# Attention of a two-block transformer kernel: maxima of four heads in a row, weights transposed four steps behind in eight places, products of values behind the scores two groups later

## The chip, the core and the metric

The kernel runs on one core of one Trainium2 chip. The metric is the device time of one execution in microseconds (us). A core has TensorE (PE: matrix products and transpositions, written to PSUM), VectorE (DVE), ScalarE (ACT), GpSimd (POOL) and the DMA queues, here issued by SyncE (SP). Each engine runs its own instructions in order; between engines they wait on semaphores.

## What is computed

Two blocks on 256 tokens of width 1024. The first has two layers; each joins a Fourier branch, a spatial gate and an attention of eight heads, and the change lies in this attention. In layer 0 the queries are 256 context and 256 image tokens, in layer 1 the 256 image tokens alone.

```python
def _attend(q, k, v):
    s = jnp.einsum('bqhd,bkhd->bhqk', q, k).astype(jnp.float32) * (A_QK ** -0.5)
    p = jax.nn.softmax(s, axis=-1).astype(v.dtype)
    return jnp.einsum('bhqk,bkhd->bqhd', p, v)
...
        k_all = jnp.concatenate([ky, kx], axis=1)
        v_all = jnp.concatenate([vy, vx], axis=1)
        ox = _blocked_attention(qx, k_all, v_all) * jax.nn.silu(ax)
        x = x + gate[:, None, :] * (jnp.concatenate([fx, gx, ox], axis=-1) @ w_out[l])
        if l < DEPTH - 1:
            b = y.shape[0]
            oy = _attend(qy, ky, vy).reshape(b, y.shape[1], A_WIDTH) * jax.nn.silu(ay)
            y = y + gate_c * (jnp.concatenate([fy, gy, oy], axis=-1) @ w_out[l])
```

The second block (dilated attention, convolution, feed-forward) is not touched.

## The kernel before

Everything stands in one program for each engine, written out in its order by hand. Weights come by DMA in blocks of 128 x 1024 through four places `raw`; ACT makes the high part `whi` (L1047) and DVE the low part `wlo` (L1539) of each, up to four blocks (ACT) or three (DVE) ahead of PE; products with them are sums of three (L397 to L412).

The attention of a layer works on items i: pairs of a token tile t of 128 queries and a head h, eight heads to a tile. Layer 0 has 32 items; the first 16 (context tiles) see 256 keys, all others 512. Layer 1 has 16 items with 512 keys. Each engine loops over the same steps i.

- PE: at every fourth step `scores` of four heads (L766, L769), into PSUM banks 0 to 3. At step i `turned(i - 3)` transposes the normalized weights of an item (L778; one transposition for each 128 keys). At steps 3, 7, ... two `values` calls multiply values and transposed weights of items i - 7 to i - 4 (L793) into a bank that the token tile holds for its eight heads. Between them stand products that have nothing to do with the softmax: `BESIDE` gives at which step the halves of an agate, ggate or gu product come, and where the spatial gate's product comes (`gws`, L689: step 24 in layer 0, step 11 in layer 1); `BEGUN` gives where the first four k blocks of a w_out product come.
- DVE: at step i the maximum of item i (L1951) and the normalization of item i - 1 (`norm`: reciprocal L1958, multiplication L1960), then gates, low parts, and the spatial gate's PSUM reads (L1800, with L1803). `out_gate` (L1965) takes a finished tile from its bank.
- ACT: at step i the exponential of item i with its sum (L1295), the copy `pt` of the transposed weights of item i - 3 from PSUM (L1302), high parts of the mixed gates (L1286), the output's high part (L1307).

Weights of item i lie in place i % 4 of `Pb` (512 columns each). The maximum of item i has to wait for the exponential of item i - 4, since both use one column. PSUM has eight banks. While the attention runs, all but the scores take their bank from 4 to 7 (`ps.low = 4`), the one used longest ago; whoever takes a bank waits until its last user has been read. Only at the last items banks 0 to 3 serve too. Some matrix records count double in the trace: an f32 product of one instruction can leave two records.

Of the kernel before, what the change touches and what calls it, by code (L numbers as in the profile page):

```python
# [11 lines left out]
ACT = mybir.ActivationFunctionType  # L12
AX = mybir.AxisListType

P = 128
# [189 lines left out]
def geometry(K):  # L205

    G = []
    for l in range(2):
        g = State()
        o = 0  # L210

        def area(n):
            nonlocal o
            a = K.AF[:, o:o + n]
            o += n
            return a

        N = TT if l == 0 else 256
        g.N, g.x0 = N, TT - N
        g.cs = slice(g.x0, TT)  # L220
        g.tiles = list(range(g.x0 // P, 4))
        g.fg = area(2 * N).rearrange("p (k n) -> p k n", k=2)
        g.ug = area(2 * N).rearrange("p (k n) -> p k n", k=2)
        g.ag = area(4 * N).rearrange("p (k n) -> p k n", k=4)
        g.gv = area(1024)
        g.Pb = area(4 * 512)
        g.kr = area(4 * 32)
        g.cqh, g.cql = (K.lat[:, 1024 * i:1024 * i + 2 * N].rearrange("p (k n) -> p k n", k=2) for i in (1, 2))
        tq = area(2 * 768)
        g.stat = area(240 if l == 0 else 288)  # L230
        tq2 = area(1536) if l == 1 else None
        scr2 = area(1536)
        g.V = area(4 * 512).rearrange("p (t n) -> p t n", t=4)
        g.krx, g.krt = area(128), area(128)
        g.Qn = area(1024).rearrange("p (y j n) -> p y j n", y=2, j=4)
        g.Qr = area(512).rearrange("p (y j n) -> p y j n", y=2, j=2)
        area(256)
        g.PT = area(4 * 512)
        ko = o
        g.Kn = area(4 * TT).rearrange("p (j n) -> p j n", j=4)  # L240
        g.Kr = area(2 * TT).rearrange("p (j n) -> p j n", j=2)
        end = o
        o = ko
        g.fi = area(2 * TT).rearrange("p (k n) -> p k n", k=2)
        g.W12 = area(1024).rearrange("p (c k n) -> p c k n", c=2, k=2)
        g.Vf = area(4 * 512).rearrange("p (t n) -> p t n", t=4)
        end = max(o, end)
        assert end <= K.NAF, end
        g.late = K.AF[:, end - 8192:end]
        g.X = [tq, K.wk[:, 0:1536], tq2]  # L250
        parts = [x.rearrange("p (y c) -> p y c", y=2) if x is not None else None for x in g.X]
        g.Xn = [x[:, :, 0:512].rearrange("p y (h d) -> p y h d", h=8) if x is not None else None for x in parts]
        g.Xr = [x[:, :, 512:768].rearrange("p y (h d) -> p y h d", h=8) if x is not None else None for x in parts]
        g.scr = [K.AF[:, ko - 3072:ko - 1536], K.AF[:, ko - 1536:ko], scr2]
        g.st_of = [(48, 96, 112), (144, 160, 176), (192, 208, 224)] if l == 0 else [(144, 0, 0), (160, 0, 0), (176, 0, 0)]
        g.gsq = scr2[:, 0:1024]
        G.append(g)
    g = State()
    o = 0
    g.Q2 = area(3 * 1024).rearrange("p (g j n) -> p g j n", g=3, j=4)  # L260
    g.K2 = area(3 * 1024).rearrange("p (g j n) -> p g j n", g=3, j=4)
    g.V2 = area(2 * 1536).rearrange("p (t g n) -> p t g n", t=2, g=3)
    g.U = area(4 * 286).rearrange("p (m n) -> p m n", m=4)
    g.CV = area(4 * 256).rearrange("p (m n) -> p m n", m=4)
    g.Gt = area(16 * 256).rearrange("p (m n) -> p m n", m=16)
    g.P2 = area(4 * 768)
    g.rot = g.P2
    g.P2T = area(4 * 768)
    g.st2 = area(16)
    g.x3t = K.AF[:, 1024:3072].rearrange("p (t n) -> p t n", t=2)  # L270
    g.l2g, g.l2b = K.AF[:, 3072:4096], K.AF[:, 4096:5120]
    g.yt = K.AF[:, 6144:8192].rearrange("p (t n) -> p t n", t=2)
    assert o <= K.NAF, o
    G.append(g)
    return G
# [24 lines left out]
LATE = (24, 11)  # L300
# [4 lines left out]

def out_step(l, t):

    return max(8 * (t - 2 * l) + 11, LATE[l] + 4 + (t if l == 0 else 0))


def halves(*places):
# [30 lines left out]
def tensor_program(K, e):  # L342
# [244 lines left out]
    def layer(l):  # L587
        g = K.G[l]
# [183 lines left out]
        def turned(i):  # L772
            nk = 2 if items[i][0] < 2 else 4
            key = (l, "pT", i)
            pe.wait_ge(V[l, "p", i], *ps.take(key))
            for j in range(nk):
                o = i % 4 * 512 + j * P
                n = e.transpose(ps.ap(key, P, j * P), g.Pb[:, o:o + P], C("ident"))  # L778
            n.then_inc(*M.up(key))

        def values(i):
# [21 lines left out]
        for i in range(ni + 4):  # L803
            ps.low = 4 if i < ni - 1 else 0
            if i < ni and i % 4 == 0:
                scores(i)
            if 0 <= i - 3 < ni:
                turned(i - 3)
            if i in BESIDE[l]:
                nm, m, a = BESIDE[l][i]  # L810
                if nm == "gws":
                    spatial()
                elif a == 0:
                    half = lin_first((l, nm, m), "w_in", l, (OFF[nm] + P * m, P), 4, xh, xl, N, ht)
                else:
                    lin_rest(half, xh, xl, N, ht, ht)
                    if (nm, m) == ("gu", 1):
                        M.mark(("hread", l))
            if l == 0 and i == 3:
                q_proj(1)  # L820
            if i in BEGUN[l]:
                m = BEGUN[l][i]
                begun.append(lin_first((l, "wout", m), "w_out", l, (P * m, P), 4, xh, xl, N, mt))
            if i >= 7 and i % 4 == 3:
                values(i - 7)
                values(i - 5)
            if l == 0 and i == 7:
                for y in range(2):
                    heads_T("k", 1, 0, y)
            if l == 0 and i in (11, 15):  # L830
                heads_T("q", 1, 1, i // 15)
# [203 lines left out]
def scalar_program(K, e):  # L1035
# [69 lines left out]
    def layer(l):  # L1105
# [184 lines left out]
        def exps(i):  # L1290
            t, h = items[i]
            n = (2 if t < 2 else 4) * P
            z = i % 4
            ac.wait_ge(V[l, "max", i])
            e.activation(g.Pb[:, z * 512:z * 512 + n], ps.ap((l, "s", i), n), ACT.Exp, bias=g.stat[:, 64 + z:65 + z], accum_out=g.stat[:, 68 + z:69 + z]).then_inc(*A.up((l, "exp", i)))  # L1295
            ps.give((l, "s", i), A.now())

        def pt(i):
# [9 lines left out]

        ni = len(items)
        for i in range(ni + 4):  # L1310
            if i < ni and i % 4:
                exps(i)
            if 0 <= i - 3 < ni:
                pt(i - 3)
            if i < ni and i % 4 == 0:
                exps(i)
            if i - 1 in BESIDE[l] and not soon(l, i - 1) and (BESIDE[l][i - 1][2] or BESIDE[l][i - 1][0] == "gws"):
                beside(*BESIDE[l][i - 1][:2])
            if l == 0 and i == 0:
                squares("k", 1, 0, 2, V[l, "gvr"])  # L1320
            if soon(l, i):
                beside(*BESIDE[l][i][:2])
            if l == 0 and i == 7:
                for y in range(2):
                    heads_T("k", 1, 0, y)
            if l == 0 and i in (11, 15):
                heads_T("q", 1, 1, i // 15, M[l, "s", 8 * (i // 15) + 7])
            if i in BESIDE[l] and BESIDE[l][i][0] != "gws":
                highs((l, *BESIDE[l][i][:2]))
            if l == 0 and i == 2:  # L1330
                highs((l, "uq", 1, 1), 0)
            if l == 0 and i == 3:
                q_take(1, 1, M[l, "qT", 0, 1, "r"])
            if l == 0 and i == 4:
                squares("q", 1, 1, 2, V[l, "ksum", 1])
            if 0 <= i - LATE[l] < 4:
                mix_high(i - LATE[l])
            for t in tiles:
                if i == out_step(l, t):
                    out(t)  # L1340
            if i in BEGUN[l]:
                highs((l, "wout", BEGUN[l][i]), 4 - BEGUN[l][i])
# [184 lines left out]
def vector_program(K, e):  # L1527
# [126 lines left out]
    def layer(l):  # L1654
# [298 lines left out]
        def norm(i):  # L1953
            z = i % 4
            sm = g.stat[:, 68 + z:69 + z]
            pb = g.Pb[:, z * 512:z * 512 + (2 if items[i][0] < 2 else 4) * P]
            dv.wait_ge(A[l, "exp", i])
            e.reciprocal(sm, sm).then_inc(*V.up())  # L1958
            dv.wait_ge(V.now())
# [11 lines left out]

        ni = len(items)
        for i in range(ni + 4):
            if i < ni:
                maxes(i)
            if 0 <= i - 1 < ni:
                norm(i - 1)
            if soon(l, i):
                beside(*BESIDE[l][i][:2])
            if i - 1 in BESIDE[l] and not soon(l, i - 1) and BESIDE[l][i - 1][2] and BESIDE[l][i - 1][0] in ("gu", "gws"):  # L1980
# [8 lines left out]
            if l == 0:  # L1989
# [19 lines left out]
                        rope("q", 1, 1, 2, y)  # L2009
                if i in (11, 15):  # L2010
                    heads_T("q", 1, 1, i // 15, M[l, "s", 8 * (i // 15) + 7])
            if 0 <= i - 4 and items[i - 4][1] == 7:
                out_gate(items[i - 4][0])
            if i in BESIDE[l] and BESIDE[l][i][0] != "gws":
                lows((l, *BESIDE[l][i][:2]))
            if 0 <= i - 1 - LATE[l] < 4:
# [628 lines left out]
```

## Time and profile before

| | |
|---|---|
| median of three runs | 882.8 us (882.31 to 886.06) |
| profiled execution | 886.38 us, its span 884.5 us |
| granted TensorE clock, mean | 0.989 of full speed |
| busy share | PE 96%, weight loads 80%, DVE 71%, ACT 51%, POOL 3% |
| attention of layer 0 / layer 1 | about 132 to 252 us / 359 to 416 us of the span |

Busy shares are means over stages. What matters to the total is where PE, busy nearly always, stands idle, and who released it then.

### The profile page before, as it was taken

The numbers are of one execution on the slowest core, as the hardware profiler recorded it, in microseconds if no ns is written. First come the engines' busy times: TensorE is split into PE (matmuls) and PEld (weight loads), VectorE is DVE, ScalarE is ACT, GpSimd is POOL, SyncE is SP. The second block draws the span as 40 slices with busy tenths as digits, with TensorE's granted clock in tenths as the row PEclk, the third lists the DMA queues.
The fourth block names the chain that finished last, engine by engine and source line by source line (L and its number), as shares of the span: only waits on it lengthen the run. The fifth ranks groups of instructions, "written<-read, shape, count | busy, mean of one in ns | idle before, by whom it ended". The sixth has DMA issues, their size and how long they took to land.

```text
span 884.5 us, 13546 instructions
## 1 busy us (share of the span) xinstructions
PE 852.4 (96%) x5432; PEld 705.2 (80%) x5432; DVE 625.5 (71%) x1242; ACT 448.9 (51%) x782; POOL 23.4 (3%) x19
## 2 busy tenths in 40 slices
PE   7999999999899999998999999999999999999996
PEld 4578567766677788777998888988999888888885
DVE  3545766865636779765699999977588765665665
ACT  3353635554623565655544444566554665555552
POOL 0000000000000000000003112000000000000000
PEclk8998999999999999999999999999999999999999
DMA  9775542300263134221565665442366356545551
GB/s 350 302 292 202 212 181 96 97 13 26 95 239 123 41 104 153 97 86 58 172 211 169 198 190 181 151 135 61 106 200 208 117 203 205 188 171 212 179 178 48
DMA packets 40718, 138.27 MB, mean 156 GB/s; under 512 B 4432, under 2 KB 4560, under 8 KB 40400
## 3 DMA queue, kind: packets, MB, share of 16 engines
q1 hardware_dynamic: 40224, 134.41, 44.7%
q10 hardware_dynamic: 432, 3.00, 0.9%
q8 instruction: 43, 0.70, 0.3%
q14 instruction: 19, 0.16, 0.1%
HBM read 136.34 MB, written 1.05 MB: 155 GB/s over the span
## 4 chain that ended last, share of the span: by engine, by line
PE 80%; DVE 11%; ACT 4%; DMA 2%; issue 1%; SPq 0%; POOLq 0%; DVEq 0%; POOL 0%; ACTq 0%
PE ps L425 8%; PE ps L1007 6%; PE ps L380 5%; PE ps L381 5%; PE ps L470 5%; PE ps L472 5%; PE ps L471 5%; PE ps L426 4%; PE ps L385 4%; DVE wlo L1539 2%; PE ps L500 2%; PE ps L793 2%; PE ps L769 2%; PE ps L408 1%; PE ps L409 1%; PE ps L412 1%
## 5 line engine op out<-in xcount | busy, mean ns | idle before, releaser
L1539 DVE TENSOR_TENSOR wlo<-raw,whi 128x1024 fp32r<-128x1024 f32 (+3 forms) x213 | 240.6, 1153 | 26.9 <-ACT whi L1047 26.7
L1047 ACT ACTIVATE whi<-raw 128x1024 fp32r<-128x1024 f32 (+3 forms) x213 | 211.4, 1003 | 92.7 <-DMA raw<-wpack 38.7
L380 PE MATMUL ps<-hx,whi 128*128 128x256 f32 (+1 forms) x384 | 115.5, 301 | 1.1 <-DVE nrm L1580 1.1
L425 PE MATMUL ps<-hx,whi 128*128 128x512 f32 x320 | 113.8, 399 | 0.0
L381 PE MATMUL ps<-hx,whi 128*128 128x256 f32 (+1 forms) x384 | 112.2, 292 | 0.0
L385 PE MATMUL ps<-hx,wlo 128*128 128x256 f32 (+1 forms) x332 | 97.0, 292 | 0.0
L426 PE MATMUL ps<-hx,wlo 128*128 128x256 f32 x320 | 89.8, 281 | 0.0
L380 PEld LDWEIGHTS ps<-hx,whi 128*128 128x128 f32 x384 | 73.5, 191 | 4.6 <-issue 3.1
L381 PEld LDWEIGHTS ps<-hx,whi 128*128 128x128 f32 x384 | 73.5, 191 | 2.0 <-issue 0.7
L470 PE MATMUL ps<-whi,hx 128*128 128x512 f32 (+1 forms) x192 | 72.4, 377 | 0.9 <-DVE lat L1675 0.9
L425 PEld LDWEIGHTS ps<-hx,whi 128*128 128x128 f32 x320 | 60.2, 188 | 14.5
L471 PE MATMUL ps<-wlo,hx 128*128 128x512 f32 (+1 forms) x192 | 71.5, 372 | 0.0
L472 PE MATMUL ps<-whi,hx 128*128 128x512 f32 (+1 forms) x192 | 71.5, 372 | 0.0
L385 PEld LDWEIGHTS ps<-hx,wlo 128*128 128x128 f32 x332 | 63.5, 191 | 1.1
L426 PEld LDWEIGHTS ps<-hx,wlo 128*128 128x128 f32 x320 | 60.5, 189 | 0.7
L2070 DVE SCALAR_TENSOR_TENSOR AF<-AF,cst 128x256 f32<-128x256 f32 x120 | 57.9, 526 | 0.4
L1007 PE MATMUL ps<-whi,hx 128*128 128x512 f32 x176 | 51.2, 392 | 0.0
L1302 ACT ACTIVATE AF<-ps 128x512 f32<-128x512 f32 (+1 forms) x48 | 25.0, 522 | 39.4 <-PE ps L778 30.8
L1295 ACT ACTIVATE AF<-ps,AF 128x512 f32<-128x512 f32 (+1 forms) x48 | 29.5, 616 | 27.5 <-DVE AF L1951 27.1
L470 PEld LDWEIGHTS ps<-whi,hx 128*128 128x128 f32 x192 | 37.2, 194 | 6.6 <-DVE lat L1675 1.1
L472 PEld LDWEIGHTS ps<-whi,hx 128*128 128x128 f32 x192 | 37.2, 194 | 5.6
L471 PEld LDWEIGHTS ps<-wlo,hx 128*128 128x128 f32 x192 | 37.2, 194 | 5.4
(326 smaller groups left out, 1643.9 us busy)
## 6 DMA issues: line engine op xcount, KB each, us to landing
raw<-wpack SPq DMA_DIRECT2D x181, 512.0 KB, 4.0
AF<-wmod SPq DMA_DIRECT2D x48, 512.0 KB, 6.2
raw<-wpack SPq DMA_DIRECT2D x24, 256.0 KB, 3.1
raw<-wpack SPq DMA_DIRECT2D x6, 384.0 KB, 3.3
XT<-xin SPq DMA_DIRECT2D x4, 512.0 KB, 6.8
raw<-wpack SPq DMA_DIRECT2D x4, 432.0 KB, 4.8
cst<-cpack ACTq DMA_DIRECT2D x1, 1349.0 KB, 8.6
AF<-l2rows ACTq DMA_DIRECT2D x1, 1024.0 KB, 6.3
```

Source lines behind the costliest of these rows:

```text
L380: e.matmul(o, wh[:, b], xh(k), start=j == 0, stop=False, skip_group_check=True)
L381: e.matmul(o, wh[:, b], xl(k), start=False, stop=False, skip_group_check=True)
L385: e.matmul(o, wl[:, b], xh(k), start=False, stop=False, skip_group_check=True)
L425: e.matmul(ps.ap(key, 512).rearrange("p (s n) -> p s n", s=2), wh[:, b], K.hx[:, :, k, 0:256], start=k == 0, stop=False, skip_group_check= ...
L426: i = e.matmul(ps.ap(key, 256), wl[:, b], hh[:, k, 0:256], start=False, stop=k == KD - 1, skip_group_check=True)
L470: e.matmul(o, xh(k)[:, ts], wh[:, b], start=k == 0, stop=False, skip_group_check=True)
L471: e.matmul(o, xh(k)[:, ts], wl[:, b], start=False, stop=False, skip_group_check=True)
L472: i = e.matmul(o, xl(k)[:, ts], wh[:, b], start=False, stop=k == KD - 1, skip_group_check=True)
L1007: i = e.matmul(ps.ap(("fd", t), 512, 512 * q), y[:, f % 8, x], w[:, 512 * q:512 * q + 512], start=f == 0 and y is K.fh and w is wh, stop=f ...
L1047: e.activation(W.hi(i), W.raw(i), ACT.Copy).then_inc(*HI.up(j))
L1539: e.tensor_tensor(W.lo(i), W.raw(i), W.hi(i), ALU.subtract).then_inc(*LO.up(j))
L2070: e.scalar_tensor_tensor(out=g.CV[:, m, :], in0=g.U[:, m, j:j + 256], scalar=w, in1=g.CV[:, m, :], op0=ALU.mult, op1=ALU.add).then_inc(*V. ...
```

## The change

The maxima of a group's four heads are taken in a row at the group's first step, and `norm(i)` comes at step i. ACT takes exponentials up to one step earlier and the copies one or two steps later. `turned` goes from three steps behind to four, so that a group transposes the weights of the group before it. For that, weights get eight places `Pw` in place of four (256 columns wide for the first 16 items of layer 0; later four places of `Pb` and four made of `tq`, free by then, and 512 columns `spare`). The products of values of a group move from the end of the next group to right behind the scores of the group after that; only the last group's stay at the end. `out_gate` goes from 11 to 12 steps behind a tile's first item, except at the last tile.

```diff
+        spare = area(512)
...
+        wide = [tq[:, 0:512], tq[:, 512:1024], tq[:, 1024:1536], spare]
+        g.Pw = [g.Pb[:, 256 * (i % 8):256 * (i % 8) + 256] if l == 0 and i < 16 else wide[i % 4] if (i % 8 < 4) == (l == 0) else g.Pb[:, 512 * (i % 4):512 * (i % 4) + 512]
+                for i in range(32)]
...
-    return max(8 * (t - 2 * l) + 11, LATE[l] + 4 + (t if l == 0 else 0))
+    return min(max(8 * (t - 2 * l) + 12, LATE[l] + 4 + (t if l == 0 else 0)), (35, 19)[l])
...
             if i < ni and i % 4 == 0:
                 scores(i)
-            if 0 <= i - 3 < ni:
-                turned(i - 3)
+            if i >= 8 and i % 4 == 0:
+                values(i - 8)
+                values(i - 6)
+            if 0 <= i - 4 < ni:
+                turned(i - 4)
...
-            if i >= 7 and i % 4 == 3:
-                values(i - 7)
-                values(i - 5)
+            if i == ni + 3:
+                values(ni - 4)
+                values(ni - 2)
...
-            ac.wait_ge(V[l, "max", i])
+            ac.wait_ge(V[l, "max", i], M[l, "pT", i - 8] if i >= 8 else None, M[l, "pT", 15] if l == 0 and 20 <= i < 24 else None)
...
-            if i < ni and i % 4:
-                exps(i)
-            if 0 <= i - 3 < ni:
-                pt(i - 3)
-            if i < ni and i % 4 == 0:
-                exps(i)
+            for j in ((i, i + 1), (i + 1,), (i + 1,), ())[i % 4] if i < ni else ():
+                exps(j)
+            for j in ((), (i - 5,), (i - 5,), (i - 5, i - 4))[i % 4]:
+                if j >= 0:
+                    pt(j)
...
+            if i < ni and i % 4 == 0:
+                for j in range(i, i + 4):
+                    maxes(j)
             if i < ni:
-                maxes(i)
-            if 0 <= i - 1 < ni:
-                norm(i - 1)
+                norm(i)
...
-            if 0 <= i - 4 and items[i - 4][1] == 7:
-                out_gate(items[i - 4][0])
+            for t in tiles:
+                if i == min(8 * (t - tiles[0]) + 12, ni + 3):
+                    out_gate(t)
```

PE in layer 0, around the group of heads 24 to 27, which holds the spatial product (scores L766 and L769, transpositions L778, spatial product L689, values L793), before:

```order
540 L793 MATMUL ps<-AF 64x128 x16
541 L766 MATMUL ps<-AF 128x512 x4
542 L769 MATMUL ps<-AF 128x512 x4
543 L778 MATMUL ps<-cst,AF 128x128 x4
544 L689 MATMUL ps<-raw,AF 64x128 x16
545 L778 MATMUL ps<-cst,AF 128x128 x12
546 L793 MATMUL ps<-AF 64x128 x16
547 L766 MATMUL ps<-AF 128x512 x4
```

The same place in the changed kernel (scores L770 and L773, values L796, transpositions L781, spatial product L693):

```order
539 L770 MATMUL ps<-AF 128x512 x4
540 L773 MATMUL ps<-AF 128x512 x4
541 L796 MATMUL ps<-AF 64x128 x16
542 L781 MATMUL ps<-cst,AF 128x128 x4
543 L693 MATMUL ps<-raw,AF 64x128 x16
544 L781 MATMUL ps<-cst,AF 128x128 x12
545 L770 MATMUL ps<-AF 128x512 x4
546 L773 MATMUL ps<-AF 128x512 x4
```

The product of values stands behind the scores and belongs to heads 16 to 19, and the four transpositions are those of heads 20 to 23; before, they were those of heads 21 to 24, and the product behind them used two of them.

DVE in layer 1, from the maximum of head 12 on (maximum L1951, normalization L1958 and L1960, spatial gate L1800 and L1803, low part of the mixed gates L1932), before:

```order
456 L1951 TENSOR_REDUCE AF<-ps 128x1
457 L1958 RECIPROCAL AF<-AF 128x1
458 L1960 TENSOR_SCALAR AF<-AF 128x512
459 L1800 TENSOR_TENSOR wk<-ps,cst 128x256
460 L1803 TENSOR_TENSOR AF<-wk,AF 128x256
461 L1800 TENSOR_TENSOR wk<-ps,cst 128x256
462 L1803 TENSOR_TENSOR AF<-wk,AF 128x256
463 L1932 SCALAR_TENSOR_TENSOR hx<-AF,hx 128x256
464 L1951 TENSOR_REDUCE AF<-ps 128x1
465 L1958 RECIPROCAL AF<-AF 128x1
466 L1960 TENSOR_SCALAR AF<-AF 128x512
467 L1932 SCALAR_TENSOR_TENSOR hx<-AF,hx 128x256
```

The same place in the changed kernel (L1956; L1963 and L1965; L1805 and L1808; L1937; L1970 is `out_gate`, which stood ahead of this group before):

```order
424 L1956 TENSOR_REDUCE AF<-ps 128x1 x4
425 L1963 RECIPROCAL AF<-AF 128x1
426 L1965 TENSOR_SCALAR AF<-AF 128x512
427 L1805 TENSOR_TENSOR wk<-ps,cst 128x256
428 L1808 TENSOR_TENSOR AF<-wk,AF 128x256
429 L1805 TENSOR_TENSOR wk<-ps,cst 128x256
430 L1808 TENSOR_TENSOR AF<-wk,AF 128x256
431 L1970 TENSOR_TENSOR AF<-ps,AF 128x4x128
432 L1937 SCALAR_TENSOR_TENSOR hx<-AF,hx 128x256
433 L1963 RECIPROCAL AF<-AF 128x1
434 L1965 TENSOR_SCALAR AF<-AF 128x512
435 L1937 SCALAR_TENSOR_TENSOR hx<-AF,hx 128x256
```

All four maxima and one normalization now stand ahead of the gate's reads of PSUM; one maximum and one normalization stood there before.

ACT in layer 1, around the exponentials of heads 12 to 15 (exponential L1295, copy of transposed weights L1302, high part of the mixed gates L1286), before:

```order
238 L1286 ACTIVATE hx<-AF 128x256
239 L1302 ACTIVATE AF<-ps 128x512
240 L1295 ACTIVATE AF<-ps,AF 128x512
241 L1286 ACTIVATE hx<-AF 128x256
242 L1295 ACTIVATE AF<-ps,AF 128x512
243 L1302 ACTIVATE AF<-ps 128x512
244 L1286 ACTIVATE hx<-AF 128x256
245 L1295 ACTIVATE AF<-ps,AF 128x512
246 L1302 ACTIVATE AF<-ps 128x512
247 L1286 ACTIVATE hx<-AF 128x256
248 L1295 ACTIVATE AF<-ps,AF 128x512
249 L1302 ACTIVATE AF<-ps 128x512
```

The same place in the changed kernel (L1301, L1308, L1292):

```order
211 L1308 ACTIVATE AF<-ps 128x512 x3
212 L1292 ACTIVATE hx<-AF 128x256
213 L1301 ACTIVATE AF<-ps,AF 128x512 x2
214 L1292 ACTIVATE hx<-AF 128x256
215 L1301 ACTIVATE AF<-ps,AF 128x512
216 L1308 ACTIVATE AF<-ps 128x512
217 L1292 ACTIVATE hx<-AF 128x256
218 L1301 ACTIVATE AF<-ps,AF 128x512
219 L1308 ACTIVATE AF<-ps 128x512
220 L1292 ACTIVATE hx<-AF 128x256
221 L1308 ACTIVATE AF<-ps 128x512 x2
```

Two exponentials now stand ahead of the group's first copy, and two copies stand behind the last one.

## Rows read from the trace of the kernel before

**Rows 1.** The page, busy time of each engine in us (share of the span).

```profile
PE 852.4 (96%) x5432; PEld 705.2 (80%) x5432; DVE 625.5 (71%) x1242; ACT 448.9 (51%) x782; POOL 23.4 (3%) x19
```

**Rows 2.** Stretches: from:to, length, busy PE, PEld, DVE, ACT, POOL, clock, DMA share, GB/s.

```profile
132.40:252.00 119.60, 112.04 (x751) 83.23 (x752) 77.32 (x178) 61.36 (x134) 0.00 (x0) 1.00 0.19 62
252.00:359.00 107.00, 104.33 (x631) 86.80 (x629) 79.08 (x171) 55.94 (x96) 0.00 (x0) 1.00 0.41 140
359.00:416.00 57.00, 51.65 (x445) 40.90 (x446) 38.58 (x83) 30.84 (x65) 0.00 (x0) 0.97 0.24 84
```

**Rows 3.** Waits of PE, first layer, 130 to 252: total us, times, longest.

```profile
PE ps L793 <- ACT AF L1302: 1.7, 1, 1.7
...
PE ps L778 <- DVE wk L1800: 1.3, 2, 0.9
PE ps L778 <- DVE AF L1965: 1.1, 1, 1.1
...
PE ps L678 <- DVE AF L1810: 0.5, 1, 0.5
PE ps L766 <- ACT AF L1295: 0.4, 1, 0.4
PE ps L793 <- ACT AF L1295: 0.3, 1, 0.3
```

**Rows 4.** Waits of PE, second layer, 355 to 416.

```profile
PE ps L766 <- ACT AF L1295: 1.6, 1, 1.6
PE ps L778 <- DVE AF L1960: 1.5, 1, 1.5
```

**Rows 5.** Timeline of PE, first layer: start, us, what, records, [idle before, releaser].

```profile
210.70 1.97 PE L793 MATMUL ps<-AF 128*64 128x128 f32 x32
212.60 1.14 PE L766 MATMUL ps<-AF 32*128 32x512 f32 x8
...
216.18 1.97 PE L689 MATMUL ps<-raw,AF 128*64 128x128 f32 x32
...
225.56 1.14 PE L766 MATMUL ps<-AF 32*128 32x512 f32 x8 [0.41 <-ACT AF L1295]
...
228.55 1.10 PE L778 MATMUL ps<-cst,AF 128*128 128x128 f32 x8
229.40 0.48 PE L397 MATMUL ps<-hx,whi 128*128 128x512 f32 x1
```

**Rows 6.** Timeline of PE, second layer, heads 12 to 15.

```profile
393.47 1.14 PE L766 MATMUL ps<-AF 32*128 32x512 f32 x8
...
401.18 3.68 PE L793 MATMUL ps<-AF 128*64 128x128 f32 x32
```

**Rows 7.** Stretch 402 to 404, columns as in rows 2.

```profile
402.00:404.00 2.00, 2.00 (x22) 1.73 (x20) 1.84 (x5) 1.84 (x5) 0.00 (x0) 0.50 0.00 0
```

**Rows 8.** Timeline of DVE, first layer, spatial group and the next.

```profile
218.38 0.69 DVE L1800 TENSOR_TENSOR wk<-ps,cst 128x512 f32<-128x512 f32 x1
...
219.90 0.69 DVE L1800 TENSOR_TENSOR wk<-ps,cst 128x512 f32<-128x512 f32 x1
...
227.79 0.69 DVE L1951 TENSOR_REDUCE AF<-ps 128x1 f32<-128x512 f32 x1 [1.10 <-PE ps L769]
228.40 0.15 DVE L1958 RECIPROCAL AF<-AF 128x1 f32<-128x1 f32 x1
228.59 0.49 DVE L1960 TENSOR_SCALAR AF<-AF 128x512 f32<-128x512 f32 x1
```

**Rows 9.** ACT, second layer, by line and shape: count, busy us, mean ns, idle before.

```profile
L1295 ACT ACTIVATE AF<-ps,AF 128x512 f32<-128x512 f32 x16 | 11.0, 687 | 7.4 <-DVE AF L1951 7.3
L1302 ACT ACTIVATE AF<-ps 128x512 f32<-128x512 f32 x16 | 9.5, 592 | 13.2 <-PE ps L778 11.1 <-PE ps L793 2.1
...
L1295 ACT ACTIVATION_READ_ACCUMULATOR AF<-ps,AF 128x1 f32 x16 | 3.1, 194 | 0.0
L1286 ACT ACTIVATE hx<-AF 128x256 fp32r<-128x256 f32 x4 | 1.7, 413 | 0.0
```

More of the change, by code:

```diff
@@ L776, in turned @@
             for j in range(nk):
-                o = i % 4 * 512 + j * P
-                n = e.transpose(ps.ap(key, P, j * P), g.Pb[:, o:o + P], C("ident"))
+                n = e.transpose(ps.ap(key, P, j * P), g.Pw[i][:, j * P:(j + 1) * P], C("ident"))
             n.then_inc(*M.up(key))
@@ L1293, in exps @@
             z = i % 4
-            ac.wait_ge(V[l, "max", i])
-            e.activation(g.Pb[:, z * 512:z * 512 + n], ps.ap((l, "s", i), n), ACT.Exp, bias=g.stat[:, 64 + z:65 + z], accum_out=g.stat[:, 68 + z:69 + z]).then_inc(*A.up((l, "exp", i)))
+            ac.wait_ge(V[l, "max", i], M[l, "pT", i - 8] if i >= 8 else None, M[l, "pT", 15] if l == 0 and 20 <= i < 24 else None)
+            e.activation(g.Pw[i][:, 0:n], ps.ap((l, "s", i), n), ACT.Exp, bias=g.stat[:, 64 + z:65 + z], accum_out=g.stat[:, 68 + z:69 + z]).then_inc(*A.up((l, "exp", i)))
             ps.give((l, "s", i), A.now())
@@ L1955, in norm @@
             sm = g.stat[:, 68 + z:69 + z]
-            pb = g.Pb[:, z * 512:z * 512 + (2 if items[i][0] < 2 else 4) * P]
+            pb = g.Pw[i][:, 0:(2 if items[i][0] < 2 else 4) * P]
             dv.wait_ge(A[l, "exp", i])
```

## Prediction

> **What bounds the kernel now.** TensorE (PE) is busy 96% of the span [rows 1], so time can only be won where it stands idle. The table by stretches says where that is: 7.6 us of the 119.6 us of the first layer's attention, 5.4 of 57.0 us in the second layer's, and 2.7 us in the 107 us between them [rows 2]. Next comes PE's chain of waits in the two attentions [rows 3, 4]. Some waits have nothing to do with the softmax (the last head's output going through VectorE and ScalarE to w_out). The others are short, once each, at places where a group of four heads is too short to cover its own chain scores, maximum, exponential, normalization, transposition, copy, product. Both bad places are the groups that hold the spatial-gate product instead of a w_in product. I therefore read these two groups instruction by instruction [rows 5, 6]. What the reader is to see: in the first layer the group from 212.60 to 225.56 takes 12.96 us, though its matrix work is short. In the second, heads 12 to 15 run from 393.47 to 404.86, and the product of values there takes 3.68 us where the same 32 records take 1.97 us elsewhere [rows 5, 6]: the granted clock was 0.50 in that stretch [rows 7], so this is the half level, 1.2 GHz, after PE had been mostly waiting.
>
> **The change, part by part.** No matrix, vector or scalar operation and no DMA is added or removed; only places, waits and order change. I work out the new order with durations of the old rows, as starts, counted from a group's scores. PE: scores of 512 columns 2.99 (225.56 to 228.55), one transposition of four blocks 0.43 (two in 0.85), a whole product of values 1.90 (210.70 to 212.60), the spatial product, like it 32 records of 1.97 busy, also 1.90 [rows 5]. VectorE (DVE): first maximum at 2.23 after the scores' start (225.56, 227.79), each further one 0.60 later, a normalization 0.6 (0.19, then 0.49 that overlaps its neighbour), the two PSUM readers of the spatial gate 1.52 apart [rows 5, 8]. ScalarE (ACT): an exponential 0.69 and its accumulator read 0.19, some 0.67 in step (0.69 and 0.19 overlap), a copy of a transposed head 0.59, some 0.48 in step, a high half of the mixed gates 0.41, some 0.3 in step [rows 9].
>
> *First layer, spatial group (heads 24 to 27).* Content: 2.99 + 4 x 0.43 + 1.90 + 1.90 = 8.5 us, so 12.96 hides 4.5 us of loss. Now the product of heads 16 to 19 stands right behind the scores and the transpositions are those of heads 20 to 23, normalized a group ago; neither waits for the softmax. What is left is PSUM: only four banks serve everything but scores. The four maxima end at 2.23 + 4 x 0.60 = 4.63, a normalization follows to 5.23 and another to 5.85, then the gate reads its first bank at about 6.45 and its second at 6.45 + 1.52 = 7.97, free at 8.7. PE has its third transposition done at 2.99 + 1.90 + 0.43 + 1.90 + 2 x 0.43 = 8.1 and waits 0.6 for that second bank. Loss 4.5 becomes 0.7; **gain 3.8**, less 0.1 since some 0.1 gaps stay.
>
> *First layer, the rest.* The 1.1 us that a transposition waits for the bank of the finished token tile (out_gate) goes: that tile's last product is now issued before four more transpositions, which find other banks, and out_gate has a step more. **Gain 1.1.** The 0.3 us wait of a product for an exponential in the last group goes: **0.3** (the 0.4 us of the scores is in the 4.5 above). The 0.5 us wait of key transpositions for a gate's bank [rows 3] shrinks: those transpositions lose the product of values ahead of them, but ACT no longer has an exponential and a copy in front of the gate: **0.3**. New small waits: with ACT doing two exponentials before its first copy, the half-computed agate and one transposition find their bank 0.1 to 0.2 us late: **loss 0.3**. Together 3.7 + 1.1 + 0.3 + 0.3 - 0.3 = 5.1 us.
>
> *Second layer, first group.* The scores of heads 4 to 7 wait 1.6 us for the exponential of head 3 [rows 4], since DVE put low halves and small factors between the maxima. Four maxima in a row end at 4.63 after the scores start, ACT is done with the exponentials at about 7.1, and PE brings its next scores at about 8.8. **Gain 1.6.**
>
> *Second layer, heads 12 to 15.* Content 2.99 + 4 x 0.43 + 1.90 = 6.6 of 11.39 us: loss 4.8, of which the fallen clock is 3.68 - 1.97 = 1.7. New order: product of heads 4 to 7 at 2.99, transposition at 4.9; the next needs the bank of the first gate read, which DVE now does only behind the four maxima and a normalization, 5.3 to 5.8: 0.5 late; the one after needs the second read, taken as 0.9 later (half the columns of the 1.52): again 0.5 late. The fourth ends at 7.6. Then the product of heads 8 to 11 stands at once behind it, without weight work between, and waits for ACT: starting at 2.95, two exponentials to 4.3, a high half 4.6, exponential 5.3, copy 5.8, high half (waits for the gate) 6.6, exponential 7.3, copy 7.9, high half, copies 8.5 and 9.1. Its two parts wait 0.3 and 0.3. Loss 1.6 in place of 4.8; PE has no stretch as empty as before, so I take the clock to stay at its upper level: **gain 3.2**. Second layer 4.8.
>
> The Trainium skill, page Perfetto Trace Analysis, section Optimization Strategy, says that consistent bubbles can mean there is not enough SBUF or PSUM for the next tile. By that rule eight places of weights in SBUF alone would leave the bubbles before transpositions; the rows agree for those released by L1800, of which I keep some, and not for those released by L1960 or L1302.
>
> **Sum.** 5.1 + 4.8 = 9.9 us. The profiled execution took 886.4 us around its span of 884.5: 876.5. It lies 3.6 us above the median of the runs, 882.8. The half clock (1.7 of the gain) may be absent in the two lower runs, so from the median it is 882.8 - 9.9 = 872.9 to 882.8 - 8.2 = 874.6. I take 874.0. Nothing behind an attention should take it back: the stretch between the two has PE idle for 2.7 of 107 us, with DMA busy 0.41 [rows 2], and its waits hang on work that moves forward with PE.
>
> **Free parts.** The wait of exponentials for transposition i - 8 costs nothing: PE passed it a group earlier. The weights of heads 20 to 23 of layer 0 wait for transposition 15, issued before scores 20. The last product of each layer still has a w_out product (four k blocks) between the last transposition and itself; without this cover it would wait for the copy, about 0.7.
>
> **Rivals.** *A, waits move to banks and copies.* For: four banks, and DVE reads the gate later than now. Against: only the two spatial groups are that short. If each of the other ten groups lost 0.4 us more, 4 us of the gain go: 878. If the clock also fell in one of them, 1.7 more: 879.7.
> *B, the change does not do what it says.* PE's waits go but the time returns behind, at bank, DMA or vector work that was in time only because PE was late, or the wait at heads 8 to 11 grows to what heads 12 to 15 lost: 881 to 883. Against: the idle table between and behind.
> *C, slower.* DVE now makes three further maxima, 1.8 us, before it makes the low halves of the next weights, and PE could stand before each w_in and w_out product. Ten groups have such products: 10 x 1.8 = 18 against 9.9 gained, +8: 891. It decides from 1.4 us per group on. Against: low halves are made up to three blocks ahead, and no wait of PE for L1539 stands in rows 3 or 4; DVE is busy only 77 of 120 us there [rows 2].
> *D, the clock.* If half clock comes at a new place and the old stays, 1.7 us each. The Trainium skill, page TensorE: Matmul & The Clock Gate, section Part 1: The HAM clock gate, says that the array's clock is halved by a monitor when PE has been idle; rows 7 agree, and by this rule fewer gaps leave fewer falls. It is part of A's price.
>
> **How the numbers follow.** Forecast (871 to 878) 0.64, A 0.18, B 0.12, C 0.06. The forecast's own range is 871 (all ten small gaps of 0.1 us go as well, and a low run) to 878. The range reaches into A: 871 to 880. Half a per cent, 4.4 us, is about what a measurement here can tell from none: faster means under 878.4. That is the forecast and most of A's better half: 0.64 + 0.12 = 0.76; same is the rest of A and B, 0.18; slower 0.06.
>
> **What would show it.** In the profile after: waits of the scores for an exponential and of transpositions for a normalization gone in both attentions; the first layer's spatial group about 9.2 us between scores instead of 12.96; a wait of about 0.6 us for L1800's successor left; in the second layer's last group waits of 0.3 to 0.5 us for the gate's bank and for the copies; granted clock 1.00 throughout. Idle time of PE: 7.6 to about 3.5 us in the first, 5.4 to about 3.5 us in the second attention. Wrong it would be by a wait of PE for low halves, by maxima that start late because DVE is still at other work, or by a new half-clock stretch.

## The result and the profile after

The changed kernel takes 871.6 us (median of four, 870.63 to 873.08) against 882.6 us (880.55 to 886.06): a ratio of 0.987, 95% interval 0.9848 to 0.9893 (the ratios on record are not the quotients of the medians and differ from them by up to 0.0013). The forecast was 874.0 us in a range of 871 to 880. Timed once more, beside three of the experiments below, it took 870.9 us against 882.7 (0.9863, 0.9839 to 0.9887); one execution of the kernel before took 1680.5 us there, nearly twice the others, and is not counted. Its profiled execution took 870.63 us, its span 868.7.

The same table of stretches as in [rows 2], with the ends moved to where the attentions now begin and end:

```profile
129.30:242.50 113.20, 110.20 (x749) 82.95 (x749) 76.00 (x178) 59.98 (x134) 0.00 (x0) 1.00 0.19 64
242.50:350.00 107.50, 104.83 (x632) 87.22 (x632) 79.58 (x171) 55.77 (x95) 0.00 (x0) 1.00 0.41 141
350.00:401.50 51.50, 49.22 (x441) 38.89 (x441) 37.60 (x83) 30.46 (x66) 0.00 (x0) 1.00 0.27 93
```

PE is idle 3.0 us in the first attention (7.6 before, about 3.5 forecast) and 2.3 us in the second (5.4 before, about 3.5 forecast). The second had 0.97 of the clock and now has all of it. Between them 2.7 us are idle, as before.

I measure an attention from the start of its first scores to the first product behind its last product of values. Such lengths say more than the difference of the two profiled spans, 15.8 us, which is too large: 3.1 us of it lie before the first scores (132.49 before, 129.37 after), where nothing is changed, and 1.9 us behind the second attention (469.1 and 467.2 us; over all runs here 467.2 to 470.0). Neither is the change's. The 3.1 us are a matter of the clock. In the profile of before it stands at its lower level for parts of 12 to 22 us and again of 82 to 92 us; in that of the changed kernel only for parts of 82 to 88. With neither of the two falls (the second profile of the changed kernel) the first scores start at 126.84 us, with the earlier one alone (the run `e6_tail` below) at 130.13, with the later one alone at 129.37, with both at 132.49.

| from the profiled executions, us | before | after | won | forecast |
|---|---|---|---|---|
| first attention | 118.92 | 113.09 | 5.8 | 5.1 |
| between | 107.64 | 107.59 | 0.1 | 0 |
| second attention | 56.35 | 51.42 | 4.9 | 4.8 |

Together 10.8 us, close to the difference of the medians, 10.9. How close is in part luck: falls of the clock ahead of the attentions move an execution by several us, and for some of the runs below lengths and medians are 2 to 4 us apart.

PE's waits, first attention and then second, answer to [rows 3, 4]:

```profile
PE ps L412 <- ACT hx L1313: 1.5, 1, 1.5
PE ps L666 <- DVE AF L1963: 0.7, 1, 0.7
...
PE ps L781 <- DVE wk L1805: 0.4, 1, 0.4
PE ps L682 <- DVE AF L1815: 0.3, 1, 0.3
...
PE ps L412 <- ACT hx L1313: 1.5, 1, 1.5
PE ps L770 <- ACT AF L1216: 0.6, 1, 0.6
PE ps L781 <- DVE wk L1805: 0.5, 2, 0.3
```

No scores wait for an exponential any more, no transposition for a normalization or for the finished tile's bank (`out_gate`), and no product of values is listed with a copy. What is left of the short groups is the spatial gate's bank (L1805), once in the first attention and twice in the second.

The timeline of PE over the first attention's spatial group answers to [rows 5]:

```profile
204.93 1.14 PE L770 MATMUL ps<-AF 32*128 32x512 f32 x8
206.00 1.99 PE L773 MATMUL ps<-AF 64*128 64x512 f32 x8
207.92 1.97 PE L796 MATMUL ps<-AF 128*64 128x128 f32 x32
209.82 0.66 PE L781 MATMUL ps<-cst,AF 128*128 128x128 f32 x4
210.41 1.97 PE L693 MATMUL ps<-raw,AF 128*64 128x128 f32 x32
212.31 1.09 PE L781 MATMUL ps<-cst,AF 128*128 128x128 f32 x8
213.82 0.66 PE L781 MATMUL ps<-cst,AF 128*128 128x128 f32 x4 [0.42 <-DVE wk L1805]
214.41 1.14 PE L770 MATMUL ps<-AF 32*128 32x512 f32 x8
```

From scores to scores it is 9.48 us, before 12.96, forecast about 9.2. The wait for the gate's second bank is listed with 0.42 us; from start to start it costs 0.66 (212.31 to 213.82, less 0.85 for two transpositions), where 0.6 was forecast. VectorE in the same place: the four maxima are one row of 2.48 us (starts 0.60 apart), two normalizations follow, and the second bank is read from 213.07 to 213.76, after which PE goes on at 213.82.

```profile
207.16 2.48 DVE L1956 TENSOR_REDUCE AF<-ps 128x1 f32<-128x512 f32 x4 [1.44 <-PE ps L773]
...
211.55 0.69 DVE L1805 TENSOR_TENSOR wk<-ps,cst 128x512 f32<-128x512 f32 x1 [0.71 <-PE ps L693]
212.28 0.69 DVE L1808 TENSOR_TENSOR AF<-wk,AF 128x512 f32<-128x512 f32 x1
213.07 0.69 DVE L1805 TENSOR_TENSOR wk<-ps,cst 128x512 f32<-128x512 f32 x1
```

And PE in the second attention, heads 12 to 15, to the next group's first transposition ([rows 6] before):

```profile
380.25 1.14 PE L770 MATMUL ps<-AF 32*128 32x512 f32 x8
...
385.13 0.66 PE L781 MATMUL ps<-cst,AF 128*128 128x128 f32 x4
386.07 0.66 PE L781 MATMUL ps<-cst,AF 128*128 128x128 f32 x4 [0.28 <-DVE wk L1805]
386.99 1.09 PE L781 MATMUL ps<-cst,AF 128*128 128x128 f32 x8 [0.26 <-DVE wk L1805]
388.22 2.28 PE L796 MATMUL ps<-AF 128*64 128x128 f32 x32
390.43 0.66 PE L781 MATMUL ps<-cst,AF 128*128 128x128 f32 x4
```

This group takes 10.2 us, forecast 10.1, and holds one product of values more than the 11.4 us of before. The two transpositions behind the gate's reads start 0.94 and 0.92 us after the ones ahead of them, where one takes 0.43: 0.5 us lost each, as forecast. The product at 388.22 starts 0.4 us later than its two transpositions need and takes 2.28 us in place of 1.97. I read both as waits for copies; the profile lists neither.

### The profile page after: what moved, and what is told of

It reads as the page before. It is cut to its first block, busy times and chain, and to the rows that moved or that the text cites. A ratio compares the mean times of both kernels' runs of the same rounds, so it can differ in the third digit from the quotient of the medians.

```text
span 868.7 us, 13531 instructions
## 1 busy us (share of the span) xinstructions
PE 845.6 (97%) x5432; PEld 701.5 (81%) x5432; DVE 624.5 (72%) x1242; ACT 446.9 (51%) x782; POOL 23.4 (3%) x19
## 4 chain that ended last, share of the span: by engine, by line
PE 83%; DVE 8%; DMA 3%; ACT 3%; issue 1%; SPq 1%; POOLq 0%; DVEq 0%; POOL 0%; ACTq 0%
PE ps L429 9%; PE ps L1013 6%; PE ps L384 5%; PE ps L385 5%; PE ps L474 5%; PE ps L476 5%; PE ps L475 5%; PE ps L430 4%; PE ps L389 4%; PE ps L773 2%; PE ps L781 2%; DMA AF<-wmod 2%; PE ps L796 2%; DVE wlo L1544 2%; PE ps L504 2%; PE ps L401 2%
## 5 line engine op out<-in xcount | busy, mean ns | idle before, releaser
L1301 ACT ACTIVATE AF<-ps,AF 128x512 f32<-128x512 f32 (+1 forms) x48 | 29.2, 613 | 29.0 <-DVE AF L1956 29.0
L2297 DVE TENSOR_TENSOR AF<-AF,ps 128x256 f32<-128x256 f32 x20 | 8.4, 422 | 45.8 <-ACT AF L1514 45.8
```

## The experiments

Every variant was timed beside the kernel before. Four pairs of numbers, one number for each layer, switch the parts: MAXROW the maxima in a row; NORM the normalization at its own step; LAG the eight places, transpositions four steps behind, the order of exponentials and copies, and the later `out_gate`; VAL the products of values behind the scores. All at 1 is the changed kernel, all at 0 the one before. "Lengths" are those of the two attentions in the profile, compared with the table above.

### Each layer alone

```diff
+MAXROW, NORM, LAG, VAL = (1, 0), (1, 0), (1, 0), (1, 0)
```

> The change in layer 0's attention alone, layer 1 as before. Theory (PE's waits of each layer go by themselves, nothing takes them back): 5.8 us under the kernel before, so about 876.7; first attention about 113.1 us long, second about 56.4. Rival (the gain sits in one layer, or the granted clock makes it): under 2 us or over 9 us.

Measured: 876.3 us against 884.1 (0.9913, 0.9896 to 0.9929); first attention 113.13 us, second 56.27.

```diff
+MAXROW, NORM, LAG, VAL = (0, 1), (0, 1), (0, 1), (0, 1)
```

> The change in layer 1's attention alone. Theory: 4.9 us under the kernel before (877.7) where the run before has the half-clock product of values, 3.2 us under it where it has not. Rival (the half clock is the whole of this layer's gain): under 2 us. The sum of this and of layer 0 alone should be the whole, 10.9 us.

Measured: 879.7 us against 884.1 (0.9959, 0.9943 to 0.9975); second attention 51.42 us as in the changed kernel, first 120.58.

Both layers win by themselves, 7.8 and 4.5 us by the medians, 12.3 together against 10.9 and 11.7 of the two measurements of the whole. By lengths it is 5.8 and 4.9. For layer 0 that leaves a miss: the interval of the ratio is a gain of 6.3 to 9.2 us, and the 5.8 us expected lie below it. Where the rest comes from is open. The unchanged first attention of the second run is 1.7 us longer than the 118.92 of before, with the same waits listed, and the stretches say why. First the run with layer 1 changed, then the run with layer 0 changed, columns as in [rows 2]:

```profile
222.00:224.00 2.00, 1.87 (x10) 0.48 (x11) 1.16 (x2) 1.08 (x3) 0.00 (x0) 0.63 0.01 2
224.00:226.00 2.00, 2.00 (x6) 0.97 (x8) 0.06 (x1) 0.00 (x0) 0.00 (x0) 0.52 0.00 0
```

```profile
392.00:394.00 2.00, 1.80 (x12) 1.47 (x14) 1.75 (x6) 1.85 (x7) 0.00 (x0) 0.58 0.03 8
394.00:396.00 2.00, 2.00 (x26) 2.00 (x24) 1.86 (x5) 1.84 (x6) 0.00 (x0) 0.57 0.00 0
```

So a layer in the old order can see its clock fall to 1.2 GHz behind the old spatial group. In layer 1 it did in both profiles of that order, in layer 0 in one of two: here, and not in the profile of before. In neither of the two profiles of the changed kernel does it fall in an attention.

### Only the maxima in a row

```diff
+MAXROW, NORM, LAG, VAL = (1, 1), (0, 0), (0, 0), (0, 0)
```

> Only the four maxima in a row, in both layers; transpositions three steps behind in four places, exponentials, normalizations and products of values where they were. Theory (the short groups need the lag and the moved product, the maxima alone help where the next scores wait): about 4 to 5 us under before, 878: the scores' wait in layer 1 gone (1.6), the spatial group of layer 0 about 11.1 us instead of 12.96, the wait of 1.1 us for out_gate still there. Rival (the lag does it all): 0 to 1 us. Rival (the maxima do it all): 10 us.

Measured: 879.9 us against 884.1 (0.9958, 0.9944 to 0.9972), some 4 us. The first attention is at 115.19 us, the second, 56.11, gains almost nothing. The scores' wait in layer 1 is gone, but in its short group the first bank of the gate is now read behind four maxima, and the next transposition waits 2.2 us for it (0.6 for both banks before):

```profile
PE ps L784 <- DVE wk L1816: 2.2, 1, 2.2
```

The clock also fell again there (0.50 at 392 to 396). The spatial group of layer 0 takes 10.76 us:

```profile
208.23 1.14 PE L773 MATMUL ps<-AF 32*128 32x512 f32 x8
...
214.98 0.66 PE L784 MATMUL ps<-cst,AF 128*128 128x128 f32 x4 [0.62 <-DVE wk L1816]
216.50 0.66 PE L784 MATMUL ps<-cst,AF 128*128 128x128 f32 x4 [0.86 <-DVE wk L1816]
217.09 1.97 PE L799 MATMUL ps<-AF 128*64 128x128 f32 x32
218.99 1.14 PE L773 MATMUL ps<-AF 32*128 32x512 f32 x8
```

The 1.7 us before the product and the 0.4 before the scores of [rows 3] went with the maxima alone; the two waits for the gate's banks did not, nor did the one for `out_gate` (0.8 us here).

### Everything but the maxima

Here every exponential also stands at its own step, and the normalization one step later, as before.

```diff
+MAXROW, NORM, LAG, VAL = (0, 0), (0, 0), (1, 1), (1, 1)
...
-            for j in ((i, i + 1), (i + 1,), (i + 1,), ())[i % 4] if i < ni else ():
+            for j in (i,) if i < ni else ():
```

> The change without its first part: transpositions four steps behind in eight places and the products of values behind the scores, but maximum, exponential and (one step later) normalization of each head at its own step, as before. Theory (in the short groups the next scores wait for the last exponential, which then comes after the gate's reads): 5 to 7 us over the changed kernel, about 877; scores after the spatial group of layer 0 about 4 us late, scores of heads 4 to 7 of layer 1 1.6 us late as before. Rival (lag and places alone take the softmax off the path): 871 to 872.

Measured: 890.4 us against 884.2 (1.0072, 1.0055 to 1.0089): 6 us slower than the kernel before, and some 19 us over the changed one where 5 to 7 were expected. The attentions take 123.73 and 61.48 us, 20.7 more than in the changed kernel. The wait that I named is there, in its size, and its consequence too:

```profile
213.81 0.66 PE L784 MATMUL ps<-cst,AF 128*128 128x128 f32 x4 [0.42 <-DVE wk L1816]
218.73 2.09 PE L773 MATMUL ps<-AF 32*128 32x512 f32 x8 [4.26 <-ACT AF L1304]
220.75 3.19 PE L776 MATMUL ps<-AF 64*128 64x512 f32 x8
```

The scores after the spatial group come 4.3 us late, because the maxima of heads 26 and 27 stand behind the gate's work on VectorE (one at 215.20, the next at 217.19), and then they run at half clock: 2.09 and 3.19 us in place of 1.14 and 1.99. Such a stretch comes three times, once in the first and twice in the second attention:

```profile
218.00:220.00 2.00, 1.27 (x8) 0.52 (x8) 1.15 (x2) 2.00 (x5) 0.00 (x0) 0.50 0.59 238
370.00:372.00 2.00, 2.00 (x10) 0.50 (x4) 0.19 (x1) 0.00 (x0) 0.00 (x0) 0.50 0.28 107
406.00:408.00 2.00, 2.00 (x17) 1.67 (x14) 1.75 (x2) 1.83 (x2) 0.00 (x0) 0.50 0.00 0
```

What I had left out are the copies of transposed weights. PE's waits for them (L1311) in the first attention, then in the second:

```profile
PE ps L799 <- ACT AF L1311: 1.9, 2, 1.1
PE ps L784 <- ACT AF L1311: 1.7, 1, 1.7
...
PE ps L799 <- ACT AF L1311: 4.2, 2, 3.4
```

With the waits for an exponential (4.3 and 2.4 us) these are 7.9 and 6.6 us, and the half clock costs some 2.1 us in the first attention (218.73 to 223.87 for scores that take 2.99): nearly all of the 10.6 us that the first one is longer than in the changed kernel, and the larger part of the 10.1 of the second. The trace shows where the longest of the copies' waits comes from, 3.4 us ahead of the product at 403.35. ScalarE's copies stand right behind the exponentials of their steps, and these wait for maxima that VectorE has behind the gate's work:

```profile
400.21 0.69 ACT L1304 ACTIVATE AF<-ps,AF 128x512 f32<-128x512 f32 x1 [3.08 <-DVE AF L1967]
...
402.62 0.59 ACT L1311 ACTIVATE AF<-ps 128x512 f32<-128x512 f32 x1
```

### The products of values in their old place

```diff
+MAXROW, NORM, LAG, VAL = (1, 1), (1, 1), (1, 1), (0, 0)
```

> The whole change but for the products of values, which stand at the end of the next group as before (steps 3, 7, ...). Theory (the moved product is the work that hides the wait for the spatial gate's banks and the last copy): 3.6 us over the changed kernel, about 875.2; the spatial group of layer 0 about 11.1 us between scores instead of 9.48, in layer 1 the transposition behind the one after the scores waits about 2.3 us for the gate's bank instead of 0.3. Rival (its place is of no account, since nothing waits for the softmax any more): 871.6 to 872.2.

Measured: 880.0 us against 884.1 (0.9966, 0.9952 to 0.998), attentions 118.26 and 54.11 us: 7.9 us over the changed kernel by lengths (7.3 with the stretch between, which is 0.6 us shorter), not 3.6. What was expected in the two short groups is there: the spatial group takes 10.76 us, and in layer 1 the second transposition waits 2.2 us for the gate's bank.

```profile
394.19 0.66 PE L784 MATMUL ps<-cst,AF 128*128 128x128 f32 x4 [2.18 <-DVE wk L1816]
```

The rest are mostly waits in the first attention that I had not counted, 1.8 us for the finished tile's bank and 1.2 us, in two waits, for the bank of a copy:

```profile
PE ps L784 <- DVE AF L1981: 1.8, 1, 1.8
...
PE ps L784 <- ACT AF L1311: 1.2, 2, 0.7
```

So the old place was run again with `out_gate` back at 11 steps, ahead of the four maxima:

```diff
-                if i == (min(8 * (t - tiles[0]) + 12, ni + 3) if LAG[l] else 8 * (t - tiles[0]) + 11):
+                if i == 8 * (t - tiles[0]) + 11:
```

> The run with the products of values in their old place again, but with out_gate 11 steps behind a tile's first item, as in the kernel before, so that it stands ahead of the four maxima and not behind them. Theory (of the 7.9 us that the old place cost in the two attentions, the wait of 1.8 us for the tile's bank is out_gate's place, the rest the products'): 1.5 to 2.5 us under that run, about 878; the first layer's 1.8 us wait gone or under 0.5. Rival (that bank wait comes from the products' place alone): unchanged, 880.

Measured: 876.2 us against 884.2 (0.9905, 0.9886 to 0.9925). The first attention falls from 118.26 to 115.92 us, the wait of 1.8 us is gone, the two for copies stay. Of 7.9 us by lengths, 2.4 (2.3 of them in the first attention) belong to `out_gate` and 5.4 to the place itself; by the medians of two chips it is 3.8 us for `out_gate`, more than the 1.5 to 2.5 expected. In steps, by the two attentions and the stretch between them: the maxima alone win 4.0 us, with the normalization and the lag (`out_gate` at 11 steps) it is 6.0, and with the products in their new place, `out_gate` at 12, 10.8. With the products in their old place the later `out_gate` thus does harm. The changed kernel with `out_gate` at 11 steps was not run, so whether the later step is of use there is not shown; nor were the lag or the order of ScalarE run alone.

### Towards a faster version

The changed kernel is taken again, as the comparison on the same chip.

> The changed kernel again, beside the three that follow. About 871.6 us; 10.8 us under the kernel before on the same chip.

Measured: 870.9 us against 882.7; attentions 113.15 and 51.42 us.

The last products of a layer ahead of the last begun w_out product:

```diff
-            if i in BEGUN[l]:
-                m = BEGUN[l][i]
-                begun.append(lin_first((l, "wout", m), "w_out", l, (P * m, P), 4, xh, xl, N, mt))
             if i == ni + 3:
                 values(ni - 4)
                 values(ni - 2)
+            if i in BEGUN[l]:
+                m = BEGUN[l][i]
+                begun.append(lin_first((l, "wout", m), "w_out", l, (P * m, P), 4, xh, xl, N, mt))
```

> The changed kernel with the last two products of values of each layer ahead of the last begun w_out product (four k blocks) instead of behind it. Theory (PE waits 1.46 us in each layer for out_gate and the high half of the last tile; that work then lies beside 2.9 us of matrix work in layer 0 and 1.45 us in layer 1, while the last copy of transposed weights is covered by the first of the two products): 2.0 to 2.8 us under the changed kernel. Rival (the last product then waits as long for the copy of head 31 or 15 as is won): 0 to 0.8 us.

Measured: 868.0 us, 2.9 under the changed kernel on that chip (0.9833, 0.9809 to 0.9856 of before; the changed kernel's interval just overlaps it). The trace settles it: the wait for the output's high half, 1.5 us in each layer, is listed no more, and from the first scores of layer 0 to those of layer 1 it takes 219.2 us in place of 220.9. The products follow the last transposition at once. I read it so that the first of the two covers the copy that the second needs:

```profile
236.56 0.60 PE L781 MATMUL ps<-cst,AF 128*128 128x128 f32 x4
237.08 1.97 PE L796 MATMUL ps<-AF 128*64 128x128 f32 x32
238.98 0.50 PE L401 MATMUL ps<-hx,whi 128*128 128x512 f32 x1
```

The gate's reads of PSUM earlier:

```diff
+            gos = K.rs[:, 0:N], K.wk[:, 512:512 + N]
             for m in range(2):
-                go = K.rs[:, 0:N]
+                go = gos[m]
...
                 ps.give((l, "sp", m), V.now())
-                dv.wait_ge(V.now())
-                e.tensor_tensor(g.ug[:, m, :], go, g.ug[:, m, :], ALU.mult).then_inc(*V.up((l, "spg", m)))
+            dv.wait_ge(V.now())
+            for m in range(2):
+                e.tensor_tensor(g.ug[:, m, :], gos[m], g.ug[:, m, :], ALU.mult).then_inc(*V.up((l, "spg", m)))
...
+            if l == 1 and i == 12:
+                spatial()
             if i < ni and i % 4 == 0:
                 for j in range(i, i + 4):
                     maxes(j)
```

> The changed kernel with the spatial gate's two PSUM reads next to each other, ahead of their multiplications, and in layer 1 ahead of the four maxima of heads 12 to 15. Theory (what is left in the short groups are these banks): the waits of 0.4 us in layer 0 and 0.3 and 0.3 us in layer 1 go, and the copies behind come earlier: 0.9 to 1.4 us under the changed kernel. Rival (maxima then come late and the wait moves to a copy or an exponential): 0 to 0.3 us.

Measured: 869.8 us, 1.1 under the changed kernel by medians whose executions spread over 3 to 4 us; by lengths 0.05 and 0.2 us. The three waits for L1805 are gone, and in their place stand two others, one for the low part of a mixed gate (L1939) and one for a copy. By lengths the rival was right; the medians alone would not decide it:

```profile
PE ps L401 <- DVE hx L1939: 0.6, 1, 0.6
...
PE ps L796 <- ACT AF L1308: 0.9, 1, 0.9
```

> Both edits of the two runs before. Theory: they are at different places, so their gains add: 3.0 to 4.0 us under the changed kernel, about 868.

Measured: 867.3 us (866.3 to 868.21; 0.9824, 0.9801 to 0.9847), 3.6 under the changed kernel.

With the low part of the last mixed gate moved ahead of the maxima of heads 28 to 31 as well:

```diff
+            if l == 0 and i == LATE[0] + 4:
+                mix_low(3)
...
-            if 0 <= i - 1 - LATE[l] < 4:
+            if 0 <= i - 1 - LATE[l] < 4 - (l == 0):
                 mix_low(i - 1 - LATE[l])
```

> Tail and gate edits together, and in layer 0 the low part of the last mixed gate ahead of the four maxima of heads 28 to 31. Theory (the gate edit won nothing in layer 0 because the first w_out product then waited 0.6 us for this low part): that wait goes, first attention 0.4 to 0.6 us shorter than in the run with both edits, in all about 867.0. Rival (the maxima then come late and the next wait takes it): 867.4.

Measured: 867.3 us against 884.2 (0.9808, 0.9794 to 0.9823). The 0.6 us wait is gone and 0.3 us of a product for a copy stand behind it. From the first scores of layer 0 to those of layer 1 it takes 219.4 us, with both edits 219.3: nothing won. The three versions with the tail edit are the fastest here, 2.9 to 3.6 us under the changed kernel by medians; the tail is what is worth having.

## Why the prediction was right

- **Where the time was.** Right. All of the gain lies in the two attentions, 10.8 us by lengths against 9.9 forecast, each layer alone keeps its share, and the stretch between is as long as before.
- **The spatial group of layer 0.** Right in mechanism and size: 3.5 us against a gain of 3.7. The wait for the second gate bank is left as said (0.66 us from start to start, 0.6 forecast). The dependence taken away was larger than stated ahead of the prediction: the product that ended this group needed three of the group's own four transpositions (heads 21 to 23), not two.
- **The rest of layer 0.** The term was 1.4 us in sum and measured 2.3 (5.8 less 3.5). The small new waits for banks of copies, set at 0.3, did not come. `out_gate`'s 1.1 went, and more with it: the group that held it (178.14 to 189.51 us before, 173.04 to 182.96 after) is 1.45 us shorter. The reason given, the product's new place and one step more for `out_gate`, is not what the runs show. With the products in their old place the wait is 1.8 us with `out_gate` at 12 steps, but with `out_gate` at 11 it is gone too. So in the new order of maxima and transpositions neither of the two is needed for it.
- **Layer 1, first group.** Right: the scores of heads 4 to 7 wait no more, and the group is 2.05 us shorter (10.98 to 8.93), of which 0.43 is a transposition that moved to the next group. The maxima alone take this wait away.
- **Layer 1, heads 12 to 15.** Right: 10.2 us against 10.1. The losses at the gate's two banks are 0.5 us each as forecast, those at the copies 0.4 and 0.3 where 0.3 and 0.3 stood.
- **The clock.** Right for both profiles of the changed kernel. Of the 4.9 us that layer 1 wins by lengths 1.7 are the fallen clock, which is in the profile of before and was named as perhaps absent in other executions. How often it falls in an attention of an unprofiled execution is not on record, but the mean granted clock of each is: 0.9943 over 40 timed executions of the kernel before, 0.9951 over the nine of the changed one. Among the 40 a clock lower by 0.001 goes with some 0.56 us more, so I estimate that all changes of the clock together are worth some 0.5 us of the 10.9. That the total agrees so well with lengths that hold a whole fall is therefore in part luck. The clock does not explain the 7.8 us of layer 0 alone either (0.9952 there, 0.9942 for the kernel before on that chip).
- **Rivals.** C, low halves of the weights late, did not come: no wait for them is listed in any of these kernels' attentions. A and B did not come either, but A's mechanism showed in the gate edit, where waits of 0.3 us turned into one of 0.9. A slower kernel does come out of this change, by another way: without the maxima in a row the rest costs 6 us over the kernel before by medians, 10 by lengths.
- **From which level.** From the median the sum gave 872.9 to 874.6; I took 874.0 for a gain of 8.8, and the measured gain is 10.9. Layer 0 gave 0.7 us more than its sum. Whether the fall of 1.7 us, half taken off in the forecast, is in the common executions is not shown.

## What to carry to other kernels

A group of work too short to cover its own chain across engines is helped by taking the chain's results a group later, but only if each engine's order is moved with it. The lag with the moved products, but with maxima and exponentials still one to a step, was worse than no change: the last maxima of the short group then stood behind other work on VectorE, and the next scores waited 4.3 us for the exponential behind them. A listed wait is less than what it costs, so take the loss from start to start: from 214.98 to 216.50 in the run with the maxima alone a transposition of 0.43 us takes 1.52, a loss of 1.09, and 0.86 is listed. Last, put a piece of independent matrix work behind the last product of a chain, where it hides the way out, rather than in front, if the products' own first half can hide the way in.

## What was not expected of the hardware

In the attentions the granted clock of PE fell to its lower level (0.50, 1.2 GHz) behind stretches in which PE waited much, and not behind every such stretch. In the kernel before PE was busy 0.81 and 1.41 us of the two stretches of 2 us from 398 to 402, and the clock fell in the second. In the run with layer 1 changed it was busy 0.89 and 1.09 us from 218 to 222, and the clock fell behind that. With 1.36 and 0.32 us at 220 to 224 it kept 1.00 in the profile of before, and so it did with 0.01 us at 392 to 394 in the run with the products in their old place. While it was down, the four heads' scores took 5.14 us from start to start in place of 2.99, and a product of values 3.68 in place of 1.97. So a wait cost up to 2.1 us more than its own length.

Ahead of the attentions the clock also fell where the rows show PE busy all the time, in nine of the 13 profiles here. These are lines of before:

```profile
81.57 1.84 PE L621 MATMUL ps<-cst,wk 128*128 128x1 f32 x16
```

```profile
84.00:86.00 2.00, 2.00 (x10) 2.00 (x10) 1.07 (x7) 0.00 (x0) 0.00 (x0) 0.50 0.58 235
```

What stands there, from 81.57 to 84.56, is a row of products of one column (L621, then L625). The same row stands in the second profile of the changed kernel, and the clock keeps 1.00. The Trainium skill (page TensorE: Matmul & The Clock Gate, section Part 1: The HAM clock gate) says that a monitor halves the clock of an array that was idle. The falls in the attentions agree with it; the one at 84 us does not, if the busy rows are taken as they stand.
